# A new table of engine orders, with another order of the first loads and of the head, in an eight-core attention and delta-rule kernel

## The chip, the cores and the metric

The kernel runs as one program on the 8 cores of one Trainium2 chip, cores 0 to 3 on one die and 4 to 7 on the other. The time is the device time in microseconds (us) of the slowest core. On a core, TensorE (PE) multiplies, VectorE (DVE), ScalarE (ACT) and GpSimd (POOL) do the elementwise work, and the queue of SyncE (SP) starts nearly all transfers. PE can load weights (PEld) beside a matmul.

## The reference

One layer over 1024 tokens with model width 1024. Two branches, both fed by one projection of the normed input, are merged by gates:

```python
h = rms_norm(x, norm_w)
qa, ka, va, za, qb, kb, vb, zb, ab, bb, gate = split(h @ w_in)
ya = diff_attention(qa, ka, va, ...) * silu(za)     # 4 heads, two softmax maps subtracted, causal in chunks of 64
ob = gated_deltanet(qb, kb, vb, ab, bb, ...)        # short conv, l2 norm, chunked delta rule with decay
yb = rms_norm(ob) * silu(zb)
merged = sigmoid(gate_a) * (ya @ w_up_da) + sigmoid(gate_b) * (yb @ w_up_gdn)
out = x + merged @ w_out
```

All of it is float32.

## The kernel before

**Tiling.** Each core computes the output of its own 128 rows. Keys, values and the state of the delta rule need the earlier rows too, so each core projects 1024 rows (its own are the last, zero rows stand in front where there are fewer). x comes as 8 tiles of 128 rows, x0 to x7, through `load_x` (L666, the tile prints as `kv`, whose memory it shares). A weight comes as slabs of 128x512 through `load_slab` (L675).

**A float32 product in three matmuls.** Each operand is split in a rounded high part and the rest: ScalarE makes `w_hi` (`split_hi`, L860) and `h_hi` (`round_h`, L885), VectorE makes `h_lo` (`rest_of_h`, L1780), and the rest of a slab, `w_lo`, is made by GpSimd (`split_lo`, L756) for some slabs and by VectorE (L1985) for most. For the last third of the weights the same parts are called `w_late_hi` (L868) and `w_late_lo` (GpSimd L762, VectorE L1991). PE then runs high x high, high x rest and rest x high.

**The head.** A tile of x is squared and summed (ScalarE L878, or VectorE L1749), GpSimd raises the mean to the power -1/2 (`row_pow`, L766), VectorE scales the tile (L1774 for a whole one, L1772 for the first half of x2, x3 and x7, whose second half ScalarE scales, L893 and L913), and PE transposes it in 8 blocks (L1263, 128x128 each). When block column n of four tiles is transposed, ScalarE makes `h_hi` of n and VectorE `h_lo` of n. x0 to x3 give the first eight n, x4 to x7 the second eight. The second half is transposed among matmuls of the first job (`rest_of_x`, which waits until x4 to x6, and later x7, are scaled). `first_slab` runs the first slab of the first job as the `h_lo` come ready.

**Order.** PE works through a list of jobs (`ORDER`), counted in units of one 128x512 matmul: KB0 is the first (units 0 to 96: keys of the delta rule, tokens 0 to 511), then ab, VB0, KB1, VB1, KA0 and so on; qB stands at 744 to 776, kT7 (transposes of conv'd keys of tile 7) follows it, upA ends the stream at 1145, and the job "out" (L1718, L1719, L1723) ends the program. Everything else has a place in the table `AT`, in tenths of a unit: for PE its small steps among the matmuls, for ScalarE, VectorE and GpSimd all their steps. Only the order within an engine follows from the places; when a step runs is decided by semaphores. GpSimd's steps include `s` (`s_r`, L837, the power for the l2 norm of the delta keys of tiles 5, 6, 7), `Vd` (L789) and the carry of the state (`Sg`, L795).

**The end.** Each of four heads of the attention output is normed (`o_sq` on ScalarE L1202, `a_mean` on VectorE L2008, `a_pow` on GpSimd L833, `a_rows` on VectorE, `y_own` L2014), transposed and multiplied (upA, L1507). `gate_b` (L2021, 128x512 twice) multiplies the gates with the other branch, `gate_a` (L2029, four times 128x256) with this one, and `merge` (L2036, writing `prob_c`) adds them; PE transposes the sums (L1712), they are split (L1229, L2041), and the last product runs.

Of the kernel before, what the change touches and what calls it, by code (L numbers as in the profile page):

```python
# [24 lines left out]
P = 128  # L25
# [20 lines left out]
POOL_SPLITS = 8  # L46
BATCHES, U_RING, ROW_RING = [(0, 4), (4, 6), (6, 8)], 5, 3
# [26 lines left out]
class Job:  # L74
# [3 lines left out]
    def __init__(self, kind, arg, start, units, slabs, banks):  # L78
# [20 lines left out]
    "POOL lo": [613, 649],  # L99
    "POOL ab": [754],  # L100
    "POOL clear": [1321],
    "POOL kp": [2354, 4358, 8816],
    "POOL Vd": [3893, 4507, 5405, 7422],
    "POOL carry": [4141, 4441, 5123, 6085, 6790, 7123],
    "POOL s": [5138, 5358, 5443, 6012, 6717, 7063, 7253, 7375, 8205],
    "POOL late_lo": [8641, 8761, 9240, 9260, 9298, 9404, 9646, 9672, 9729, 9901, 9954, 10009, 10153, 10223, 10243, 10295, 10493,
        10545, 10808, 10896, 11102, 11251, 11307, 11373, 11541, 11620, 11688, 11767],
    "POOL own_lo": [9075],
    "POOL o_pow": [9174],
    "POOL yb_lo": [9838],  # L110
    "POOL a_pow": [10472, 10631, 10995, 11207],
# [10 lines left out]
    "ACT ab": [1167, 1288],
    "ACT ab_tok": [1319],
    "ACT ab_exp": [1401],
    "ACT k_sq": [1551, 1941, 1986, 2009, 3987, 4068, 4102, 4183],
    "ACT cum": [1629],
    "ACT decays": [1916],
    "ACT kp_rows": [2320, 4294],
    "ACT kp": [2342, 4355, 8107],
    "ACT decay": [2346, 2656, 2814, 3039, 4434, 4607, 4873, 5511],  # L130
    "ACT quads": [2703, 2906, 2992, 3128, 4569, 4709, 5564, 5706],
    "ACT k_tail": [2729, 3602, 4149, 4768, 5137, 5470, 7094],
    "ACT v_in": [3324, 4082, 4340, 4902, 5350, 5741, 7648, 8502],
    "ACT Yc": [3825, 3885, 3993, 4259, 4431, 4802, 5365, 5435, 5452, 7125, 7398, 7637],
    "ACT Xd": [3871, 4464, 5440, 7510],
    "ACT Vc": [3977, 4012, 4654, 4842, 5443, 5651, 7484, 7773],
    "ACT v_new": [4047, 4356, 4971, 5227, 6257, 6867, 7908, 9000],
    "ACT s": [5118, 5134, 5178, 5371, 6378, 6408, 6452, 6489, 8084],
    "ACT s_sq": [5125, 5294, 5376, 5395, 6430, 6484, 6631, 6923, 8133],
    "ACT z": [5446, 9396],  # L140
    "ACT kT": [5478, 5500, 5539, 6522, 7787, 7841, 7952, 8043, 9186],
    "ACT v": [7358, 7386, 7418, 7448, 8978, 9044, 9139, 9162],
    "ACT own_decay": [7380],
    "ACT qB": [7733, 7755, 7757, 7779],
    "ACT q_sq": [8020],
    "ACT late_hi": [8611, 8634, 8731, 9021, 9209, 9233, 9250, 9257, 9275, 9290, 9369, 9505, 9643, 9645, 9648, 9656, 9681, 9807,
        9829, 9863, 9885, 9908, 9971, 10100, 10122, 10194, 10217, 10222, 10224, 10227, 10229, 10249, 10271, 10302, 10348, 10583,
        10767, 10800, 10866, 10888, 11071, 11148, 11187, 11211, 11236, 11260, 11307, 11488, 11511, 11566, 11589, 11612, 11635,
        11658, 11682, 11705],
# [184 lines left out]
def hybrid_block(nc, x, mask, norm_w, w_in, da_q_gain, da_k_gain, da_lambda, da_out_gain, conv_w,  # L334
                 gdn_a_log, gdn_dt_bias, gdn_norm_w, w_up_da, w_up_gdn, w_out, out):
    ctx = ExitStack()
    with ctx:
# [326 lines left out]
        def _(sp):  # L664
# [1603 lines left out]
```

## Time and profile before

| | us |
|---|---|
| three timed runs | 380.56, 387.34 (median), 402.2 |
| the profiled execution | 383.32 |
| its span on the slowest core, core 3 | 381.5 |
| spans of the eight cores, 0 to 7 | 377.3, 374.3, 375.1, 381.5, 378.4, 376.2, 375.0, 377.8 |
| PE busy on core 3 | 364.9 (96%) |
| VectorE, ScalarE, GpSimd busy | 270.3 (71%), 231.3 (61%), 105.0 (28%) |

The execution is 1.8 us longer than the longest span. The cores don't talk to each other, so the slowest one alone sets the time. PE is nearly always busy; the rest of this document is about the few us in which it isn't, or in which it runs slowly.

### The profile page before, as it was taken

The page shows a single profiled execution, that of the slowest core. Times are in us where ns is not written, and L with a number is a line of the kernel's source. Part 1 is how long each engine was busy: PE and PEld are TensorE (multiplying, and loading weights), DVE is VectorE, ACT ScalarE, POOL GpSimd, SP SyncE. Part 2 cuts the span into 40 slices and gives each one's busy share as a digit, 9 for nine tenths or more (in the row PEclk, how much of TensorE's full clock was granted, in tenths as well). Part 3 has the DMA queues.
Part 4 walks back from the last instruction along what each step waited for, and adds up shares of the span by engine and source line. Part 5 has one row for each costly group of instructions (what it writes and reads, how often), then busy time and mean ns, then how long its engine had stood idle before and what let it go on. Part 6 is the DMA issues. An engine that isn't in the chain of part 4 may idle for free.

```text
span 381.5 us, 7385 instructions; the slowest of 8 cores (374.3 to 381.5 us)
## 1 busy us (share of the span) xinstructions
PE 364.9 (96%) x2688; PEld 288.9 (76%) x2688; DVE 270.3 (71%) x690; ACT 231.3 (61%) x528; POOL 105.0 (28%) x91
## 2 busy tenths in 40 slices
PE   0899999999999999999999999999999999999986
PEld 0687668777787778888788888789888757778655
DVE  2668789569999797899844953733845268978785
ACT  2777663666856695766676252345834576996560
POOL 2554000030000216103410302440023273564652
PEclk9999999999999999999958999999999999999999
DMA  7966253732435033226513413407795358667771
GB/s 202 270 189 135 67 82 80 146 62 75 118 80 129 10 82 78 68 57 138 167 32 83 107 34 83 112 12 211 180 262 193 96 194 270 214 213 229 232 263 55
DMA packets 27307, 50.62 MB, mean 133 GB/s; under 512 B 3760, under 2 KB 4232, under 8 KB 27272
## 3 DMA queue, kind: packets, MB, share of 16 engines
q1 hardware_dynamic: 26056, 48.04, 45.8%
q10 hardware_dynamic: 1216, 2.12, 3.0%
q8 instruction: 21, 0.34, 0.4%
q14 instruction: 14, 0.11, 0.1%
HBM read 49.61 MB, written 0.54 MB: 131 GB/s over the span
## 4 chain that ended last, share of the span: by engine, by line
PE 81%; DVE 8%; DMA 4%; ACT 2%; SPq 2%; issue 2%; ACTq 0%; DVEq 0%
PE PS L1354 8%; PE PS L1358 8%; PE PS L1356 8%; PE PS L1413 6%; PE PS L1338 4%; PE PS L1336 4%; PE PS L1334 4%; DMA kv<-in_x 4%; PE PS L1403 3%; PE PS L1695 2%; PE PS L1378 2%; PE PS L1597 2%; PE PS L1390 2%; PE PS L1605 2%; PE PS L1462 2%; PE PS L1419 2%
## 5 line engine op out<-in xcount | busy, mean ns | idle before, releaser
L860 ACT ACTIVATE w_hi<-w_raw 128x512 fp32r<-128x512 f32 x62 | 38.5, 628 | 26.6 <-PE PS L1358 22.9
L1985 DVE TENSOR_TENSOR w_lo<-w_raw,w_hi 128x512 fp32r<-128x512 f32 x56 | 38.0, 685 | 17.6 <-ACT w_hi L860 17.5
L762 POOL TENSOR_TENSOR w_late_lo<-w_late,w_late_hi 128x512 fp32r<-128x512 f32 x28 | 38.4, 1393 | 30.5 <-ACT w_late_hi L868 30.5
L1354 PE MATMUL PS<-w_hi,h_hi 128*128 128x512 f32 x112 | 44.9, 401 | 0.0
L1358 PE MATMUL PS<-w_hi,h_lo 128*128 128x512 f32 x112 | 44.9, 401 | 0.0
L1356 PE MATMUL PS<-w_lo,h_hi 128*128 128x512 f32 x112 | 44.6, 398 | 0.0
L837 POOL TENSOR_TENSOR s_r<-s_ss,neg_half 128x8 f32<-128x8 f32 x9 | 17.0, 1884 | 80.7 <-DVE s_ss L1931 80.6
L1848 DVE SCALAR_TENSOR_TENSOR kv<-pre,half_conv,kv 128x512 f32<-128x512 f32 x48 | 35.2, 746 | 3.5 <-ACT kv L964 3.1
L868 ACT ACTIVATE w_late_hi<-w_late 128x512 fp32r<-128x512 f32 x56 | 31.7, 628 | 0.1
L1334 PE MATMUL PS<-h_hi,w_hi 128*128 128x512 f32 x76 | 30.4, 400 | 0.4 <-DVE w_lo L1985 0.4
L1338 PE MATMUL PS<-h_hi,w_lo 128*128 128x512 f32 x76 | 30.7, 404 | 0.0
L1336 PE MATMUL PS<-h_lo,w_hi 128*128 128x512 f32 x76 | 30.1, 396 | 0.0
L1991 DVE TENSOR_TENSOR w_late_lo<-w_late,w_late_hi 128x512 fp32r<-128x512 f32 x28 | 26.0, 955 | 5.6 <-ACT w_late_hi L868 5.6
L1354 PEld LDWEIGHTS PS<-w_hi,h_hi 128*128 128x128 f32 x112 | 21.4, 191 | 4.8 <-issue 0.8
L1356 PEld LDWEIGHTS PS<-w_lo,h_hi 128*128 128x128 f32 x112 | 21.3, 190 | 4.2
L1358 PEld LDWEIGHTS PS<-w_hi,h_lo 128*128 128x128 f32 x112 | 21.2, 189 | 4.1
L789 POOL TENSOR_TENSOR V<-VX,quad_of 128x1024 f32<-128x1024 f32 x4 | 8.3, 2087 | 42.2 <-DVE VX L2182 42.2
L1336 PE MATMUL PS<-h_lo,w_early 128*128 128x512 f32 x48 | 19.6, 407 | 0.0
L1334 PE MATMUL PS<-h_hi,w_early 128*128 128x512 f32 x48 | 19.4, 405 | 0.0
L1338 PE MATMUL PS<-h_hi,w_early 128*128 128x512 f32 x48 | 19.0, 395 | 0.0
L1263 PE MATMUL PS<-ident,kv 128*128 128x128 f32 x64 | 11.4, 332 | 6.5 <-DVE kv L1774 5.7
L1334 PEld LDWEIGHTS PS<-h_hi,w_hi 128*128 128x128 f32 x76 | 14.3, 188 | 3.5 <-DVE w_lo L1985 0.8
(321 smaller groups left out, 906.1 us busy)
## 6 DMA issues: line engine op xcount, KB each, us to landing
w_raw<-in_w_in SPq DMA_DIRECT2D x92, 256.0 KB, 3.6
w_late<-in_w_in SPq DMA_DIRECT2D x18, 512.0 KB, 5.0
kv<-in_x SPq DMA_DIRECT2D x8, 512.0 KB, 9.4
w_late<-in_w_out SPq DMA_DIRECT2D x8, 512.0 KB, 5.3
grow<-g_dram ACTq DMA_DIRECT2D x8, 256.0 KB, 3.7
w_late<-in_w_up_gdn SPq DMA_DIRECT2D x4, 512.0 KB, 5.7
w_late<-in_w_up_da SPq DMA_DIRECT2D x4, 512.0 KB, 5.3
key_mask<-in_mask SPq DMA_DIRECT2D x1, 512.0 KB, 5.2
```

Source lines behind the costliest of these rows:

```text
L762: pool.tensor_tensor(late_lo(s), place, late_hi(m).bitcast(F32), ALU.subtract).then_inc(late_lo_ready.sem, 1)
L860: act.activation(hi, place, ACT.Copy).then_inc(w_hi_ready.sem, 1)
L868: act.activation(late_hi(m), place, ACT.Copy).then_inc(late_hi_ready.sem, 1)
L1334: pe.matmul(bank, hi[:, cols], h_hi[:, k, toks], start=k == 0, stop=False)
L1336: pe.matmul(bank, hi[:, cols], h_lo[:, k, toks], start=False, stop=False)
L1338: mm = pe.matmul(bank, lo[:, cols], h_hi[:, k, toks], start=False, stop=k == NK - 1)
L1354: pe.matmul(bank, h_hi[:, k, toks], hi, start=k == 0, stop=False)
L1356: pe.matmul(bank, h_hi[:, k, toks], lo, start=False, stop=False)
L1358: mm = pe.matmul(bank, h_lo[:, k, toks], hi, start=False, stop=k == NK - 1)
L1848: dve.scalar_tensor_tensor(out=dst, in0=window(tap), scalar=half_conv[:, channel, tap:tap + 1], in1=dst, op0=ALU.mult, op1=ALU.add).then_i ...
L1985: dve.tensor_tensor(lo, slab_place(s)[0], hi.bitcast(F32), ALU.subtract).then_inc(w_lo_ready.sem, 1)
L1991: dve.tensor_tensor(late_lo(s), slab_place(s)[0], late_hi(m).bitcast(F32), ALU.subtract).then_inc(late_lo_dve_ready.sem, 1)
```

## The change

Four parts. (1) SP issues slabs 3 and 4 ahead of x4, then x4, x5, slab 5, x6, slab 6, x7, slab 7. (2) The rounding of slab 0 goes from ScalarE to VectorE, and ScalarE, VectorE and GpSimd have another order of their head steps. (3) PE gets nine matmuls on a constant (`keep_streaming`) before the first transposes, two and one more between them, and repeats six transposes; and the first three slabs are worked off together (`first_slabs`) instead of the first alone. (4) All places in `AT` are new. Nothing else is computed.

```diff
 AT = {
-    "POOL lo": [613, 649],
+    "POOL lo": [570, 790],
...
-    "DVE gate_b": [10987, 11083],
-    "DVE gate_a": [11404, 11417, 11449, 11481],
-    "DVE merge": [11435, 11467, 11499, 11540],
+    "DVE gate_b": [11453, 11455],
+    "DVE gate_a": [11456, 11457, 11460, 11461],
+    "DVE merge": [11458, 11459, 11462, 11463],
...
             for t in range(4):
                 load_x(t)
-            for s in range(3):
+            for s in range(RAW_RING):
                 load_slab(s)
             for t in range(4, NT):
                 load_x(t)
-                load_slab(t - 1)
+                if t > 4:
+                    load_slab(t)
...
             pool.wait_ge(x_scaled.sem, x_scaled.at(3))
-            for s in range(3):
+            for s in range(4):
                 split_lo(s)
             row_pow(4)
+            split_lo(4)
             row_pow(5)
-            split_lo(3)
             row_pow(6)
-            split_lo(4)
+            split_lo(5)
             row_pow(7)
-            split_lo(5)
...
-            split_hi(0)
             for n in range(2):
                 round_h(n)
+            act.wait_ge(w_hi_ready.sem, w_hi_ready.at(0))
             split_hi(1)
             for n in range(2, 4):
                 round_h(n)
             split_hi(2)
-            square_rows(5)
             round_h(4)
             split_hi(3)
+            round_h(5)
+            round_h(6)
+            split_hi(4)
+            round_h(7)
+            square_rows(5)
             square_rows(6)
-            round_h(5)
-            split_hi(4)
+            split_hi(5)
             square_rows(7)
-            round_h(6)
-            split_hi(5)
-            round_h(7)
+            split_hi(6)
...
-            def first_slab(job, s, toks):
+            def first_slabs(job, toks):
+
+                def high(c, k):
+                    pe.wait_ge(w_hi_ready.sem, w_hi_ready.at(SLABS[job.slabs[k]].split))
+                    pe.wait_ge(h_lo_ready.sem, h_lo_ready.at(max(c, k)))
+                    hi, bank = split_place(SLABS[job.slabs[k]].split)[0], bank_for(job.banks[c])
                     for part in (h_hi, h_lo):
-                        pe.matmul(bank, hi[:, c * P:(c + 1) * P], part[:, 0, toks], start=part is h_hi, stop=False)
+                        pe.matmul(bank, hi[:, c * P:(c + 1) * P], part[:, k, toks], start=k == 0 and part is h_hi, stop=False)
                         yield
...
+                for step in range(HEADS):
+                    for k in range(min(step, FIRST_SLABS)):
+                        yield from high(step, k)
+                    if step < FIRST_SLABS:
+                        for c in range(step + 1):
+                            yield from high(c, step)
+                    for k in range(min(step, FIRST_SLABS)):
+                        for c in range(HEADS):
+                            if max(c, k + 1) == step:
+                                yield from low(c, k)
...
+            def keep_streaming(n):
+
+                for _ in range(n):
+                    pe.matmul(PS[:, 0, 3 * P:4 * P], ident[:, :], ident[:, :], start=True, stop=True)
+
+            keep_streaming(9)
             for t in range(4):
...
+                keep_streaming((2, 1, 0, 0)[t])
...
+            place, loaded, turn, _ = slab_place(0)
+            dve.wait_ge(loaded.sem, loaded.at(turn))
+            dve.tensor_copy(split_place(0)[0], place).then_inc(w_hi_ready.sem, 1)
             for n in range(4):
                 rest_of_h(n)
+            rest_of_h(4)
+            rest_of_h(5)
             square_rows(4)
             mean_square(4)
```

The order of PE's first instructions, before. `x_scaled` and `x_scaled_act` are the marks that VectorE and ScalarE set when a tile of x is scaled; the x8 groups are one tile each.

```order
L1520 MATMUL PS<-ident,h_own 128x8 [waits norm_loaded,consts_ready]
L1263 MATMUL PS<-ident,kv 128x128 [waits x_scaled]
L1263 MATMUL PS<-ident,kv 128x128 x7
L1263 MATMUL PS<-ident,kv 128x128 [waits x_scaled]
L1263 MATMUL PS<-ident,kv 128x128 x7
```

And now, in the changed kernel.

```order
L1526 MATMUL PS<-ident,h_own 128x8 [waits norm_loaded,consts_ready]
L1531 MATMUL PS<-ident 128x128 x9
L1258 MATMUL PS<-ident,kv 128x128 [waits x_scaled]
L1258 MATMUL PS<-ident,kv 128x128 x7
L1531 MATMUL PS<-ident 128x128 x2
L1258 MATMUL PS<-ident,kv 128x128 [waits x_scaled]
L1258 MATMUL PS<-ident,kv 128x128 x7
L1531 MATMUL PS<-ident 128x128
```

Matmuls that wait for nothing but the first constants now stand ahead of the first tile's transposes, and among them.

GpSimd around the end of the delta rule's recurrence, before (`s_r` are the powers of tiles, `V` the last `Vd`, `Sg` carries).

```order
L837 TENSOR_TENSOR s_r<-s_ss,neg_half 128x8
L795 TENSOR_TENSOR Sg<-S,egl 128x512
L837 TENSOR_TENSOR s_r<-s_ss,neg_half 128x8 x2
L789 TENSOR_TENSOR V<-VX,quad_of 128x1024
L837 TENSOR_TENSOR s_r<-s_ss,neg_half 128x8
```

And the same stretch now.

```order
L832 TENSOR_TENSOR s_r<-s_ss,neg_half 128x8
L784 TENSOR_TENSOR V<-VX,quad_of 128x1024
L790 TENSOR_TENSOR Sg<-S,egl 128x512
L832 TENSOR_TENSOR s_r<-s_ss,neg_half 128x8 x4
```

The powers of tiles 5, 6 and 7 now all stand behind the last `V` and a carry.

VectorE at the end, before: from the norm of the last head to the merges.

```order
L2021 SCALAR_TENSOR_TENSOR gates<-gates,scratch 128x512
L2008 TENSOR_SCALAR o_ms<-o_ss,l_sq 128x1
L1991 TENSOR_TENSOR w_late_lo<-w_late,w_late_hi 128x512
L2014 SCALAR_TENSOR_TENSOR y_own<-o_raw,o_r,z 128x128
L1991 TENSOR_TENSOR w_late_lo<-w_late,w_late_hi 128x512
L2029 SCALAR_TENSOR_TENSOR gates<-gates,PS 128x256 x2
L2036 TENSOR_TENSOR prob_c<-gates 128x256
L2029 SCALAR_TENSOR_TENSOR gates<-gates,PS 128x256
L2036 TENSOR_TENSOR prob_c<-gates 128x256
```

And now.

```order
L2028 TENSOR_SCALAR o_ms<-o_ss,l_sq 128x1
L2011 TENSOR_TENSOR w_late_lo<-w_late,w_late_hi 128x512
L2034 SCALAR_TENSOR_TENSOR y_own<-o_raw,o_r,z 128x128
L2041 SCALAR_TENSOR_TENSOR gates<-gates,scratch 128x512
L2011 TENSOR_TENSOR w_late_lo<-w_late,w_late_hi 128x512
L2041 SCALAR_TENSOR_TENSOR gates<-gates,scratch 128x512
L2049 SCALAR_TENSOR_TENSOR gates<-gates,PS 128x256 x2
L2056 TENSOR_TENSOR prob_c<-gates 128x256 x2
```

Both `gate_b` moved from ahead of the last `y_own` to between it and the first `gate_a`, and the second merge goes ahead of the third `gate_a`.

## Rows read from the trace of the kernel before

**Rows 1.** Span and mean granted clock of the two slowest cores.

```profile
core 3: 381.5 us, clock 0.987
core 4: 378.4 us, clock 1.000
```

**Rows 2.** Waits of PE on core 3: us in total, times, longest.

```profile
PE PS L1263 <- DVE kv L1774: 5.7, 1, 5.7
...
PE PS L1308 <- DVE h_lo L1780: 1.2, 2, 0.9
PE PS L1263 <- DVE kv L1772: 0.8, 1, 0.8
...
PE PS L1334 <- DVE w_lo L1985: 0.4, 1, 0.4
```

**Rows 3.** Timeline of core 4, PE: transposes in its head.

```profile
14.34 3.67 PE L1263 MATMUL PS<-ident,kv 128*128 128x128 f32 x16 [2.08 <-DVE kv L1772]
```

**Rows 4.** Timeline of core 3: transposes of x4 to x7 among the matmuls of KB0.

```profile
30.68 0.33 PE L1263 MATMUL PS<-ident,kv 128*128 128x128 f32 x1 [0.76 <-DVE kv L1772]
...
34.27 1.03 PE L1263 MATMUL PS<-ident,kv 128*128 128x128 f32 x8
```

**Rows 5.** Core 3, 189 to 200 us: PE, PEld, DVE, ACT, POOL busy, PEclk, DMA share, GB/s.

```profile
189.00:200.00 11.00, 10.45 (x134) 9.22 (x134) 6.05 (x15) 7.33 (x18) 3.01 (x2) 0.64 0.12 29
```

**Rows 6.** Timeline of core 3's head: start, duration, engine, line, count, idle before.

```profile
12.23 1.04 DVE L1772 TENSOR_SCALAR kv<-kv,row_r 128x512 f32<-128x512 f32 x2
...
14.90 1.27 ACT L885 ACTIVATE h_hi<-PS,vec 128x512 fp32r<-128x512 f32 x2 [0.82 <-PE PS L1263]
...
15.62 1.41 DVE L1780 SCALAR_TENSOR_TENSOR h_lo<-PS,vec,h_hi 128x512 fp32r<-128x512 f32 x2 [2.35 <-ACT h_hi L885]
...
16.52 0.47 PE L1308 MATMUL PS<-h_hi,w_hi 128*128 128x512 f32 x1 [0.89 <-DVE h_lo L1780]
...
20.25 0.39 PE L1334 MATMUL PS<-h_hi,w_hi 128*128 128x512 f32 x1
...
22.97 0.39 PE L1334 MATMUL PS<-h_hi,w_hi 128*128 128x512 f32 x1
```

**Rows 7.** Timeline of core 3, ScalarE: the square of x6.

```profile
24.05 1.06 ACT L878 ACTIVATE sq_junk<-kv 128x1024 f32<-128x1024 f32 x1 [2.36 <-DMA kv<-in_x]
```

**Rows 8.** Timeline of core 3 at the end.

```profile
358.40 0.31 ACT L1202 ACTIVATE act_junk_a<-o_raw 128x128 f32<-128x128 f32 x1
...
360.01 4.22 POOL L762 TENSOR_TENSOR w_late_lo<-w_late,w_late_hi 128x512 fp32r<-128x512 f32 x3
...
360.08 1.35 DVE L2014 SCALAR_TENSOR_TENSOR y_own<-o_raw,o_r,z 128x128 f32<-128x128 f32 x1 [0.44 <-POOL o_r L833]
...
361.36 1.75 DVE L1991 TENSOR_TENSOR w_late_lo<-w_late,w_late_hi 128x512 fp32r<-128x512 f32 x1
...
364.47 0.75 DVE L2029 SCALAR_TENSOR_TENSOR gates<-gates,PS 128x256 f32<-128x256 f32 x2 [1.36 <-PE PS L1507]
```

**Rows 9.** Groups of VectorE instructions by line: `gate_b`.

```profile
L2021 DVE SCALAR_TENSOR_TENSOR gates<-gates,scratch 128x512 f32<-128x512 f32 x2 | 1.4, 680 | 0.0
```

**Rows 10.** Timeline of core 3: GpSimd's `Sg`, `s_r`, `V`, and VectorE's scaling of tile 7.

```profile
244.48 1.03 POOL L795 TENSOR_TENSOR Sg<-S,egl 128x512 f32<-128x512 f32 x1
...
250.81 1.64 POOL L837 TENSOR_TENSOR s_r<-s_ss,neg_half 128x8 f32<-128x8 f32 x1 [2.23 <-DVE s_ss L1931]
...
252.41 1.90 POOL L789 TENSOR_TENSOR V<-VX,quad_of 128x1024 f32<-128x1024 f32 x1
...
255.65 0.69 DVE L1937 TENSOR_TENSOR pre<-pre,s_r 128x512 f32<-128x512 f32 x1
```

**Rows 11.** The eight loads of x on core 3, from issue to landing.

```profile
DMA to landing us min/median/max: 5.3/9.4/16.2
```

**Rows 12.** Timeline of core 3, SP: the issues of x6 and of x7.

```profile
7.72 0.69 SPq L666 DMA_DIRECT2D kv<-in_x  x1
...
15.90 0.45 SPq L666 DMA_DIRECT2D kv<-in_x  x1
```

More of the change, by code:

```diff
@@ L46 @@
 POOL_SPLITS = 8
+FIRST_SLABS = 3
 BATCHES, U_RING, ROW_RING = [(0, 4), (4, 6), (6, 8)], 5, 3
@@ L98 @@
 AT = {
-    "POOL lo": [613, 649],
[L100 to L107, printed above, removed]
@@ L122 @@
[L122 to L133, printed above, removed]
@@ L134 @@
[L134 to L149, printed above, removed]
@@ new lines @@
+    "POOL ab": [900],
+    "POOL clear": [1400],
+    "POOL kp": [2390, 4370, 9402],
+    "POOL Vd": [3930, 4240, 5370, 7490],
+    "POOL carry": [4450, 4590, 5331, 6380, 6670, 7530],
+    "POOL s": [5330, 5400, 5430, 6300, 6710, 7560, 7590, 7670, 9400],
+    "POOL late_lo": [9401, 9405, 9406, 9407, 9408, 9450, 9580, 9620, 9670, 9920, 9970, 10110, 10180, 10240, 10310, 10520, 10590, 10670,
+        10810, 10880, 11451, 11452, 11453, 11454, 11455, 11456, 11457, 11458],
+    "POOL own_lo": [9403],
@@ new lines @@
+    "DVE first": [3260, 4850, 6090],
+    "DVE col": [3350, 3400, 3460, 3510, 3570, 3590, 3620, 3650, 3680, 3710, 3730, 3740, 3750, 3770, 4860, 4910, 4911, 4930, 4982, 5080,
+        5110, 5111, 5150, 5180, 5200, 5220, 5240, 5270, 6180, 6181, 6320, 6350, 6420, 6450, 6470, 6500, 6570, 6660, 6720, 6761, 6820, 6840],
+    "DVE spread": [3810, 3980, 5290, 6850],
+    "DVE X0": [3830, 4030, 5300, 6910],
+    "DVE updX": [3900, 4246, 5340, 7450],
+    "DVE V32": [3910, 4247, 5350, 7460],
+    "DVE cornX": [3970, 4530, 5430, 7660],
@@ new lines @@
+    "DVE carried": [4120, 4561, 4990, 5370, 6630, 7160, 8160],
+    "DVE rest": [4243, 4761, 5230, 5540, 6770, 7811, 9403],
+    "DVE s": [5301, 5320, 5401, 6260, 6510, 7190, 7220, 7630, 9402],
+    "DVE s_scale": [5371, 5440, 5460, 6380, 7680, 7700, 7701, 7710, 9406],
+    "DVE z": [6190, 9520],
+    "DVE decayed_q": [8290],
+    "DVE intra": [8530],
+    "DVE late_lo": [9404, 9405, 9410, 9411, 9670, 9671, 9690, 9720, 9740, 9770, 10070, 10080, 10100, 10200, 10490, 10510, 10770, 10790,
+        10830, 10900, 11451, 11454, 11464, 11468, 11469, 11471, 11472, 11473],
@@ L711, in _ @@
             sp.dma_start(gain_rows[:, 1, :], gdn_norm_w.broadcast_to([P, P])).then_inc(gain_loaded.sem, 16)
-            for s in range(NT - 1, FIRST_LATE - 4):
+            for s in range(NT, FIRST_LATE - 4):
                 if s == JOBS["KA1"].slabs[0]:
@@ L915, in _ @@
                 round_h(n)
-            for s in range(6, 8):
-                split_hi(s)
+            split_hi(7)
             for n in range(NK + 4, 2 * NK):
@@ L1321, in channels @@
                 for k, s in enumerate(job.slabs):
-                    if first and k == 0:
-                        yield from first_slab(job, s, toks)
+                    if first and k < FIRST_SLABS:
+                        if k == 0:
+                            yield from first_slabs(job, toks)
                         continue
@@ L1527, in _ @@
                         pe.wait_ge(norm_ready.sem, 1)
+                        for earlier in (0, 1, 2, 0, 1, 2):
+                            transpose_x(n, earlier)
                     mm = transpose_x(n, t)
```

146 lines of the change are left out of this document (72 added, 74 removed), and 52 rows, old and new, of the table AT.

## The prediction

> **What bounds the kernel now.** I read the spans first. The slowest core is core 3 with 381.5 us, core 4 comes next with 378.4, and core 3 is the only one whose mean clock falls short, at 0.987 [rows 1]. All sums here are made against this one execution: 383.32 us, which is the span and 1.8 us around it. It lies between the fastest timed run, 380.56, and the median, 387.34; the third, 402.2, is far off. A change of under 2% (7.7 us) is what a measurement of this kernel can hardly tell from none.
>
> Next come PE's busy time, 96% of the span, and its list of waits [rows 2]. It is short. Of the first wait, 5.7 us until the first tile of x is scaled, nothing can go: the change leaves loading, squaring and scaling of x0 to x3 as they are. The waits that can go are 1.2 us for `h_lo`, 0.8 us for the second half of x, and 0.4 us for a `w_lo`, 2.4 us together. So whatever the new table does, it can give little: PE is in line nearly everywhere. What can be had besides are stretches in which PE is busy but slow. There are two. In the head, 16 transposes took 3.67 us on core 4 [rows 3], 0.23 each, while eight of x's second half took 1.03 us with their tails [rows 4], 0.13 each at most. That is the half clock (1.2 GHz against 2.4 GHz) at the kernel's start. And from 189 to 200 us core 3's granted clock was 0.64 [rows 5]: 0.36 x 11 = 4.0 us, with a little more just behind that stretch, about 5 us in all. Core 4 had nothing of the kind. No term below claims this, but a run without it is a rival.
>
> **Part A, matmuls on a constant ahead of the transposes.** On core 3 x3's first half was scaled at 12.23 + 1.04 = 13.27, and yet `h_hi` could start only at 14.90, since PE still had transposes of x2 and x3 to do, at the slow pitch [rows 6]. At full clock x3's first block would be transposed at 13.4, and the first `h_hi` could start at 13.6. From there the chain is `h_hi` 0.64 (half of 1.27), `h_lo` 0.7 (half of 1.41) and about 0.2 to the matmul, which gives 15.1 to 15.2 in place of 16.52: at best 1.4 earlier. The clock must have risen before 12.8 for this. The nine matmuls fall inside the wait of 5.7 [rows 2], so they cost nothing; but at the slow pitch they are over after 9 x 0.218 = 2.0 us, and PE is idle again until the first tile is there. If they don't raise the clock, the three dummies among the transposes and the six repeats cost: PE works in order, and x3's 8 transposes and 6 repeats at the slow pitch (14 x 0.218 = 3.05; 3.67 for 16, the last with a tail) from about 14.5, just ahead of the 14.90, put the first matmul at 17.5, 1.0 later. I take a value between the ends, nearer to the gain, because the transposes of x0 and x1 come ahead of x3's too, and on core 3 the matmuls from 16.52 on already ran quick: **-0.9**.
>
> The Trainium skill (TensorE: Matmul & The Clock Gate, on the clock gate) says that warming up is a matter of time and not of a number of matmuls, and that the same kernel warms at different moments from run to run. By that rule the term differs from core to core, between the two ends, and the sum stays where it is.
>
> **Part B, three slabs in a triangle.** The first slab's 12 matmuls took 20.25 - 16.52 = 3.73 us [rows 6]. At the pitch of the next twelve (22.97 - 20.25 = 2.72, 0.227 each) they are worth 2.72, so 1.0 went into waiting for `h_lo` and into slow matmuls. With slabs 1 and 2 interleaved there are 8 matmuls to do as soon as the second `h_lo` is there, 1.8 us, longer than the 0.7 that a further `h_lo` takes. A small wait ahead of the second `h_lo` stays, 0.2: **-0.8**. It needs `w_hi` of slabs 1 and 2 early. ScalarE makes the first between `h_hi` 1 and 2 as before, and slab 0's rounding now costs VectorE 0.7 while it would only wait for `h_hi` (2.35 idle): nothing. If A fails, all `h_lo` of the first slabs are there when the matmuls start, B gives its 1.0 in full, and A and B together come out at 0.
>
> **Part C, x's second half.** PE waited 0.76 for x7 amid the transposes [rows 4]. These now stand at units 73 to 85 rather than 52 to 68, more than 3 us later in the stream (16 x 0.227 = 3.6), of which A and B take back 1.7. So about 2 us more room against a wait of 0.8: **-0.8**. The squares of x5, x6 and x7 stand later on ScalarE, behind the first eight roundings of h; x6's starts when x6 lands, which was at 24 us before [rows 7] and which I put at 24 to 25.2 now (see D and the rivals).
>
> **Part D, the new loads' order.** Slabs 3 and 4 go ahead of x4. Before the first wait of the SP queue the same 512 KB tiles and slabs are in flight as now, except that x6 now stands behind slab 5, which waits for a free place. Cost 0 as long as x6 lands by about 25.8 (its square, the slab rounding behind it on ScalarE, and then the first `w_lo` needed on PE). See the rivals.
>
> **Part E, the end.** Before, VectorE was idle 1.36 us ahead of the first `gate_a`, which waited for PE [rows 8]. Now both `gate_b`, 0.68 each [rows 9], stand after the last `y_own`, with a `w_late_lo` between. Beside GpSimd's `w_late_lo` (three in 4.22) VectorE's took 1.75 and `y_own` 1.35 [rows 8]. In the bad case the chain from 361.36 is 1.75 for the first `gate_b`, then 1.8 for the `w_late_lo`, 0.68: 365.5, and the first `gate_a` comes 1.0 late, with nothing behind it to absorb that, as PE runs without a gap from the first output matmul on. In the good case the head's norm comes 0.7 earlier, because ScalarE now squares directly behind the PV copy (358.40 before [rows 8]), and GpSimd's third `w_late_lo` waits for ScalarE's `w_late_hi`, which now stands behind the last yT; then `gate_a` waits for PE as before, and the second merge comes one `gate_a` earlier (0.37, half of 0.75 [rows 8]), of which PE can use a part. I follow the order of the instructions to the good case: **0**, between -0.4 and +1.0.
>
> The Trainium skill (SBUF — State Buffer, on its two separate sides) says that VectorE's operations with two inputs in SBUF and GpSimd's share a port pair as an exclusive lock, held for a whole instruction. The long rows above (1.35 and 1.75 beside GpSimd) agree with it. By that rule `gate_b` is exposed too, and the bad case is what it would give with GpSimd busy throughout.
>
> **Part F, the rest of the table.** The number of instructions is the same outside the head, and PE waits hardly at all there. What can be gained is the 0.4 for a `w_lo` and a few gaps of 0.2 to 0.3 that are as short; what can be lost is any step that became late. I followed the densest places. The tightest is GpSimd's chain ahead of kT7: `V`, a carry and three powers stand in one row, 1.90 + 1.03 + 3 x 1.64 = 7.9, with the wait for `V`'s input 0.8 and the scaling on VectorE 0.69 behind it: 9.4 (up to 9.8 with a power of 2.0) [rows 10]. PE reaches kT7 after the 32 units of qB, 7.3 us, and the small steps of solve and carry among them, some 3 us by my estimate: 10.3 or a little more. It fits by under 1 us. **0**, between -0.9 and +2.
>
> **Sum**: -0.9 - 0.8 - 0.8 + 0 + 0 + 0 = -2.5, so 383.3 - 2.5 = **380.8 us**.
>
> **The rivals.**
>
> *The clock doesn't rise earlier.* For it: the dummies end long before the transposes. Against it: in every core the clock did rise within the transposes. A and B together give 0, C remains: 382.5.
>
> *No spell of slow clock in the middle.* Only one core of eight lost clock by it [rows 1, 5], and the changed kernel keeps PE as busy as before, so it may be absent or on another core. Then core 4 is the slowest, 378.4 [rows 1]; it gets A in full (its x3 came late, its 16 transposes in one run of 3.67), -1.4, and B, -0.8, and had no wait in C: 376.2 + 1.8 = 378.0; with the small waits of F gone, 376.5 to 378.
>
> *The waits of VectorE for GpSimd come back as time.* For it: VectorE's `w_late_lo` took 1.75 beside GpSimd [rows 8]. Against it: VectorE isn't the bound anywhere, PE waits for it 2.4 us in all [rows 2]. Worth the small gaps of F and nothing beyond: -0.9 to -1.6, about 379.4.
>
> *GpSimd's chain is late at kT7.* If the small steps on PE are shorter than I think, the wait is up to 9.8 - 7.3 = 2.5: 383.3. It decides when they are under 2.5 us.
>
> *Slower: x6 lands late.* The longest of the eight loads of x took 16.2 us from issue to landing [rows 11]. x6 was issued at 7.7 us [rows 12] and is now queued behind slab 5's wait for a place, which was over when x7 was issued, at 15.9. If its load then takes 16.2, it lands at 32, 6.2 us after the 25.8 at which ScalarE's next rounding is due, and PE stands for that: 380.8 + 6.2 = 387.0. With a median load of 9.4 it lands at 25.2, just in time. The point is 25.8.
>
> *A second slow spell, or a longer one.* +5: 385.8.
>
> **How the numbers follow.** The forecast's case, 379.5 to 382.2, 0.45; clock not earlier 0.14; no slow spell 0.14; small waits gained 0.09; GpSimd's chain 0.07; x6 late 0.07; a further slow spell 0.04. The range of 375.5 to 387 leaves out about 2 in 10 with the unforeseen on both sides. Faster by over 2% means below 375.6: only half of the case without a slow spell, joined with F's gain, reaches there: 0.08. Slower by over 2% (above 391.0) needs x6 late and a slow spell, or a stall that I haven't seen: 0.05. Within 2%: 0.87.
>
> **What the changed profile would show.** A: the first matmul of KB0 at 15.2 to 15.6 on core 3, and transposes of x2 and x3 at under 0.13 each. B: 36 matmuls from there to the fourth slab in 8.2 to 8.5 us. C: no wait of PE for scaled x other than the first; ScalarE's square of x6 starts by 25. E: the first `gate_a` waits for PE again. F: no wait of PE above 0.5 us between 30 and 360 us, and the powers of tiles 5 to 7 done before kT7. The prediction is wrong if PE shows a new wait of over a microsecond in the middle, if x6 lands after 26, or if the slow spell moves.

## The result, and the profile after

| | before | changed |
|---|---|---|
| timed runs | 20 | 20 |
| median, us | 383.42 | 384.76 |
| lowest, us | 380.17 | 381.41 |
| profiled execution, us (span) | 383.32 (381.5) | 382.83 (380.8) |

The ratio of the changed kernel to the kernel before is 1.0064, with a 95% interval of 1.0033 to 1.0094 (comparisons leave out executions in which one die was disturbed): about 2.4 us slower, where 2.5 us faster was forecast. The two profiled executions alone would say 0.5 us faster; the timed runs decide.

The spans and clocks of the changed kernel's cores, to be read against [rows 1]:

```profile
core 0: 380.8 us, clock 0.982
core 1: 373.5 us, clock 1.000
core 2: 379.4 us, clock 0.982
core 3: 376.5 us, clock 0.995
core 4: 373.4 us, clock 1.000
core 5: 376.8 us, clock 0.995
core 6: 378.5 us, clock 0.986
core 7: 374.9 us, clock 0.999
```

A core at full clock is *faster* than before: 373.4 to 374.9, where the seven cores of before that kept the clock had 374.3 to 378.4. But three cores of eight lost clock in the middle, and two a little in the head. The 15 timed executions of the changed kernel that the comparison keeps are 120 core executions (one core in one execution). Of these 64 had a clock under 0.99, two to seven cores each time; the 50 at 0.998 or more had a median of 374.75 us, the 38 near 0.982 one of 380.4. Of the kernel before, timed beside the experiments, only 26 of 512 had one under 0.99. The slowest core was a slowed one in all 15. Time is set by the slowest core, so what the fast ones gained is not seen.

PE's waits on core 0, as [rows 2]:

```profile
PE PS L1526 <- DMA h_own<-in_norm_w: 3.9, 1, 3.9
PE PS L1666 <- issue: 1.7, 1, 1.7
PE PS L1258 <- DVE kv L1788: 0.8, 1, 0.8
PE PS L1258 <- DVE kv L1790: 0.7, 1, 0.7
PE PS L1460 <- DVE prob_c L1995: 0.6, 1, 0.6
PE PS L1513 <- ACT yT L1228: 0.4, 1, 0.4
PE PS L1728 <- DVE prob_c L2056: 0.3, 1, 0.3
PE PS L1302 <- DVE h_lo L1796: 0.2, 1, 0.2
```

The waits for `w_lo` and for x7 are gone. Two are new: 0.6 for `prob_c` L1995, and 1.7 for "issue", that is for nothing that the profile shows. The second is where it matters. L1649, L1657 and L1666 are small steps of the delta rule's solve (Y4, X4 and Y5 of the second pair of tiles), made of 64, 64 and 32 matmuls of 32x32. The rows of PE between 116 and 123 us on core 0:

```profile
116.59 0.73 PE L1649 MATMUL PS<-VX,U 32*32 32x16 f32 x64
...
117.91 0.72 PE L1657 MATMUL PS<-Y,VX 32*32 32x16 f32 x64
...
119.68 0.59 PE L1666 MATMUL PS<-VX,U 32*32 32x32 f32 x25
121.95 0.31 PE L1666 MATMUL PS<-VX,U 32*32 32x32 f32 x7 [1.68 <-issue]
```

The step of 32 stops after 25 and goes on 1.7 us later. On the seven other cores the stop stands at the same instruction, 0.65 to 1.03 us long. Then the clock of core 0, in four stretches (busy PE, PEld, DVE, ACT, POOL, then PEclk, DMA share, GB/s):

```profile
117.00:121.00 4.00, 3.28 (x131) 2.30 (x121) 2.57 (x5) 0.98 (x2) 1.46 (x1) 1.00 0.64 137
121.00:123.00 2.00, 1.04 (x10) 0.68 (x10) 0.00 (x0) 0.69 (x3) 0.84 (x1) 1.00 0.02 5
123.00:130.00 7.00, 7.00 (x72) 5.28 (x71) 5.12 (x9) 3.51 (x7) 0.00 (x0) 0.52 0.01 2
130.00:137.00 7.00, 7.00 (x33) 6.06 (x33) 2.85 (x5) 2.79 (x8) 0.00 (x0) 0.51 0.16 37
```

PE waits for part of 119 to 122, and from 123 to 137 it is granted 0.52: the half clock, 1.2 GHz, for 13.7 us, with PE never idle. Cores 2 and 6 show the same from 121.1 us (for 13.7) and 123.2 us (for 10.2). A stretch of 13.7 costs a core about 6 us.

The head did come earlier. On core 0, as [rows 6]:

```profile
12.20 2.68 PE L1258 MATMUL PS<-ident,kv 128*128 128x128 f32 x22 [0.83 <-DVE kv L1788]
...
12.98 0.42 DVE L1812 CAST w_hi<-w_raw 128x512 fp32r<-128x512 f32 x1
13.49 1.26 ACT L880 ACTIVATE h_hi<-PS,vec 128x512 fp32r<-128x512 f32 x2 [0.19 <-PE PS L1258]
...
14.21 1.41 DVE L1796 SCALAR_TENSOR_TENSOR h_lo<-PS,vec,h_hi 128x512 fp32r<-128x512 f32 x2 [0.81 <-ACT h_hi L880]
...
15.11 0.47 PE L1302 MATMUL PS<-h_hi,w_hi 128*128 128x512 f32 x1 [0.24 <-DVE h_lo L1796]
```

22 transposes take 2.68 us, 0.12 each, and the first matmul stands at 15.11. But on cores 3 and 5 the clock rose early and fell back just when it was needed; this is core 3:

```profile
11.74 0.39 PE L1531 MATMUL PS<-ident 128*128 128x128 f32 x2
14.14 3.76 PE L1258 MATMUL PS<-ident,kv 128*128 128x128 f32 x22 [2.02 <-DVE kv L1788]
17.56 0.77 PE L1302 MATMUL PS<-h_hi,w_hi 128*128 128x512 f32 x1
```

In the table below "first" is the start of the first matmul of KB0, "to ab" the time from there to the job ab, "rest" from ab to the end, read from the timelines of the eight cores; means, and in "rest" only cores without a fall of the clock behind ab. In the profiles a clock under 0.99 goes with 10 us or more at one half.

| kernel | first | to ab | rest (cores) | cores with a fall behind 40 us | timed core executions under 0.99 |
|---|---|---|---|---|---|
| before | 16.29 | 27.61 | 332.5 (7) | 1 | 26 of 512 |
| changed | 15.70 | 26.15 | 332.6 (5) | 3 | 64 of 120 |
| e2 middle old | 15.58 | 26.15 | 334.6 (8) | 0 | 6 of 96 |
| e3 middle new | 16.26 | 27.51 | 335.2 (2) | 6 | 22 of 80 |
| e4 no dummies | 16.53 | 26.14 | 332.4 (7) | 1 | 3 of 72 |
| e5 no dummies, shifted | 17.43 | 26.14 | 333.2 (1) | 7 | 12 of 16 |
| e6 nine ahead | 15.60 | 26.13 | 332.4 (8) | 0 | 2 of 48 |
| e8 no dummies, end old | 15.89 | 26.15 | 331.3 (8) | 0 | 0 of 40 |
| e12 nine ahead, end old | 15.97 | 26.14 | 331.4 (8) | 0 | 1 of 40 |

"First" is the least certain column: the same head without dummies gave 16.53, 16.16, 15.89 and 16.01 in e4, e7, e8 and e11.

At the end the order of VectorE came out as in the good case of part E (core 0):

```profile
360.15 1.75 DVE L2041 SCALAR_TENSOR_TENSOR gates<-gates,scratch 128x512 f32<-128x512 f32 x1
361.82 0.68 DVE L2011 TENSOR_TENSOR w_late_lo<-w_late,w_late_hi 128x512 fp32r<-128x512 f32 x1
362.43 0.68 DVE L2041 SCALAR_TENSOR_TENSOR gates<-gates,scratch 128x512 f32<-128x512 f32 x1
363.81 0.75 DVE L2049 SCALAR_TENSOR_TENSOR gates<-gates,PS 128x256 f32<-128x256 f32 x2 [0.71 <-PE PS L1513]
```

The first `gate_a` waits for PE, now 0.71 instead of 1.36 [rows 8]. The other new wait is visible on core 1:

```profile
326.67 4.21 POOL L758 TENSOR_TENSOR w_late_lo<-w_late,w_late_hi 128x512 fp32r<-128x512 f32 x3
328.61 1.05 DVE L1990 SCALAR_TENSOR_TENSOR coef<-l_sum,neg_lam,coef 128x1 f32<-128x1 f32 x1
329.70 2.26 DVE L1995 SCALAR_TENSOR_TENSOR prob_c<-prob,coef 128x1024 f32<-128x1024 f32 x1
...
332.01 1.10 PE L1460 MATMUL PS<-ident,prob_c 128*128 128x128 f32 x8 [0.64 <-DVE prob_c L1995]
```

A VectorE step on one element per partition takes 1.05 us while GpSimd works beside it, and PE waits 0.64 to 0.66 us for `prob_c` on every core.

### The profile page after: what moved, and what is told of

Its sections match the earlier page's. It is cut to its first block, busy times and chain, and to the rows that moved or that the text cites. A ratio compares the mean times of both kernels' runs of the same rounds, so it can differ in the third digit from the quotient of the medians.

```text
span 380.8 us, 7455 instructions; the slowest of 8 cores (373.4 to 380.8 us)
## 1 busy us (share of the span) xinstructions
PE 368.4 (97%) x2718; PEld 293.7 (77%) x2718; DVE 281.0 (74%) x691; ACT 231.8 (61%) x527; POOL 106.1 (28%) x91
## 4 chain that ended last, share of the span: by engine, by line
PE 89%; DVE 4%; DMA 2%; issue 2%; ACT 2%; SPq 0%; ACTq 0%; DVEq 0%
PE PS L1360 8%; PE PS L1362 8%; PE PS L1364 8%; PE PS L1340 8%; PE PS L1342 7%; PE PS L1344 7%; PE PS L1419 4%; PE PS L1409 3%; DMA kv<-in_x 2%; PE PS L1396 2%; PE PS L1621 2%; PE PS L1384 2%; PE PS L1580 2%; PE PS L1425 2%; PE PS L1627 2%
## 5 line engine op out<-in xcount | busy, mean ns | idle before, releaser
L758 POOL TENSOR_TENSOR w_late_lo<-w_late,w_late_hi 128x512 fp32r<-128x512 f32 x28 | 40.2, 1458 | 10.0 <-ACT w_late_hi L863 10.0
L832 POOL TENSOR_TENSOR s_r<-s_ss,neg_half 128x8 f32<-128x8 f32 x9 | 15.9, 1768 | 82.8 <-DVE s_ss L1951 82.8
L1342 PE MATMUL PS<-h_lo,w_hi 128*128 128x512 f32 x68 | 28.6, 421 | 0.0
L1340 PE MATMUL PS<-h_hi,w_hi 128*128 128x512 f32 x68 | 28.6, 421 | 0.0
L2011 DVE TENSOR_TENSOR w_late_lo<-w_late,w_late_hi 128x512 fp32r<-128x512 f32 x28 | 26.9, 997 | 2.2 <-ACT w_late_hi L863 2.1
L1344 PE MATMUL PS<-h_hi,w_lo 128*128 128x512 f32 x68 | 28.1, 414 | 0.0
L1796 DVE SCALAR_TENSOR_TENSOR h_lo<-PS,vec,h_hi 128x512 fp32r<-128x512 f32 x16 | 11.4, 747 | 6.9 <-ACT h_hi L880 6.9
L1340 PEld LDWEIGHTS PS<-h_hi,w_hi 128*128 128x128 f32 x68 | 13.4, 197 | 3.7 <-issue 1.0
```

Source lines behind the costliest of these rows:

```text
L758: pool.tensor_tensor(late_lo(s), place, late_hi(m).bitcast(F32), ALU.subtract).then_inc(late_lo_ready.sem, 1)
L1340: pe.matmul(bank, hi[:, cols], h_hi[:, k, toks], start=k == 0, stop=False)
L1342: pe.matmul(bank, hi[:, cols], h_lo[:, k, toks], start=False, stop=False)
L1344: mm = pe.matmul(bank, lo[:, cols], h_hi[:, k, toks], start=False, stop=k == NK - 1)
L2011: dve.tensor_tensor(late_lo(s), slab_place(s)[0], late_hi(m).bitcast(F32), ALU.subtract).then_inc(late_lo_dve_ready.sem, 1)
```

## The experiments

Two theories stood at the start. **T, the table:** small steps bunched at units 412 to 420 (Y4, X4, Y5 of pair 1 were at 417, 436 and 443 before) bring the stop, and the stop brings the fall of the clock. **H, the head:** the early rise of the clock, or the dummies, makes it fall later.

**e1: the new head with the old table.**

```diff
 AT = {
-    (all places of the changed kernel)
+    (all places of the kernel before)
```

> The changed kernel (new load order, new head, dummies, three slabs at once) with the whole table AT of the kernel before. Theory T (the table): in the changed kernel the small 32x32 steps Y4, X4 and Y5 of the second pair of tiles stand together at units 412 to 420, PE has an idle gap of 0.7 to 1.7 us there, and in 3 of 8 cores the granted clock falls to one half for 10 to 14 us just behind it; the head is a gain. Then this kernel has no fall of the clock near 121 us, keeps the earlier start, and is 1 to 3 us faster than before (ratio 0.992 to 0.997). Theory H (the head): the falls come from the earlier rise of the clock, or from what the dummies do, and the table is innocent. Then falls of the clock in 3 to 5 cores per run stay, and the ratio stays at 1.004 to 1.008.

Measured: ratio 1.0019, 0.9984 to 1.0053; spans 377.1 to 380.8. No core fell near 121 us, as T wants, but the gain didn't come: the ratio is outside what either theory expected. The old table has the transposes of x's second half at units 52 to 68, where x5 to x7 aren't scaled yet in the new order of loads and squares: from the first matmul to ab it took 27.8 to 32.3 us, and the clock fell to one half behind these waits, at 31 to 32 us, on cores 2 to 5 (3.4 to 6.8 us). Head and table belong together here; e1 couldn't part them cleanly.

**e2: units 380 to 500 alone as before.**

```diff
-    "PE Y4": [3870, 4120, 5330, 7020],
-    "PE X4": [3890, 4150, 5332, 7440],
-    "PE Y5": [3930, 4200, 5370, 7500],
+    "PE Y4": [3820, 4170, 5330, 7020],
+    "PE X4": [3840, 4360, 5332, 7440],
+    "PE Y5": [3880, 4430, 5370, 7500],
...
```

> The changed kernel, with the steps at units 380 to 500 alone put back to their places of before, on all engines (so Y4, X4, Y5, V5 of the second pair are at 417, 436, 443, 456 instead of 412, 415, 420, 444). Theory T: the gap on PE at 120 us and the falls of the clock behind it go, and the ratio to before is 0.990 to 0.997. Theory H: falls as often as in the changed kernel, ratio 1.004 to 1.008. A third: something else of the new table (units beyond 500) brings falls elsewhere, then part of the loss stays.

Measured: 0.9977, 0.9937 to 1.0017, lowest 379.98 (changed: 381.41), just above the 0.990 to 0.997 that T expected. All eight cores at 0.998 or more, no stop near 120 us. Against H: the head and its dummies are all in it. But "rest" rose to 334.6, by 2.0: the old places bring a wait of 0.8 at 116 us on all cores; what the other 1.2 are wasn't followed.

**e3: the converse, units 380 to 500 of the kernel before as in the changed one.**

```diff
-    "PE Y4": [3820, 4170, 5360, 7100],
-    "PE X4": [3840, 4360, 5380, 7260],
-    "PE Y5": [3880, 4430, 5430, 7390],
+    "PE Y4": [3870, 4120, 5360, 7100],
+    "PE X4": [3890, 4150, 5380, 7260],
+    "PE Y5": [3930, 4200, 5430, 7390],
...
```

> The kernel before, with the steps at units 380 to 500 alone at their places of the changed kernel, on all engines; head and loads as before. Theory T: a gap of 0.6 to 1.7 us appears on PE between the blocks of Y5 near 125 us, the clock falls to one half behind it in 2 to 5 of 8 cores per run, and the kernel is slower than before, ratio 1.005 to 1.015. Theory H: same as before, 0.998 to 1.002, no falls there.

Measured: 1.0069, 1.0035 to 1.0103, as T expected; H, that the new head is needed for the falls, is refuted a second time. The stop stands in the step right behind Y5 on cores 1, 3, 5 and 7 (0.65 to 1.06 us), and cores 1, 3 and 5 fall at 127 to 130 us for 7 to 10 us. Two others fall at 192 us, where core 3 fell in the kernel before, and core 0 at 101 us behind a gap of 2.05, an ordinary wait for `w_lo`.

**e4: without the dummies.**

```diff
-            keep_streaming(9)
...
-                        for earlier in (0, 1, 2, 0, 1, 2):
-                            transpose_x(n, earlier)
...
-                keep_streaming((2, 1, 0, 0)[t])
```

> The changed kernel without keep_streaming and without the six repeated transposes (18 matmuls on nothing fewer, computation the same). If the dummies raise the clock early: the clock rises at 13 to 18 us as in the kernel before, x3's transposes are slow, and undisturbed cores are 1 to 2 us longer than in the changed kernel (374.4 median there). Theory H with the dummies as cause: the falls of the clock near 121 us go. Theory T: they stay, 3 to 5 cores per run, and the ratio to before is 1.007 to 1.013.

Measured: 0.9944, 0.9904 to 0.9984, lowest 377.96. The surprise of the study: T had the falls stay, and they nearly went, with the table untouched. That is what H with the dummies as its cause expected; e5 decides between it and what follows.

```profile
core 5: 381.4 us, clock 0.987
```

One core of eight fell, and it is the only one with such a stop, of 0.69 us, not in Y5 but in the step behind it, 29 matmuls further on:

```profile
124.13 0.50 PE L1667 MATMUL PS<-VX,Y 32*32 32x32 f32 x19
125.32 0.28 PE L1667 MATMUL PS<-VX,Y 32*32 32x32 f32 x7 [0.69 <-issue]
```

Core 0 does Y4, X4 and Y5 in the same bunch, without it:

```profile
117.54 0.73 PE L1640 MATMUL PS<-VX,U 32*32 32x16 f32 x64
...
118.86 0.73 PE L1648 MATMUL PS<-Y,VX 32*32 32x16 f32 x64
...
120.63 0.69 PE L1657 MATMUL PS<-VX,U 32*32 32x32 f32 x32
```

So bunching alone isn't enough, nor is the burst of small matmuls by itself. T had to be mended: without the dummies every later PE instruction stands earlier in the stream. How much earlier is not the 18 of the program. The 12 products of constants ran as 24 matmuls, here on core 0 of the changed kernel, and with the six repeats that makes 30:

```profile
L1531 PE MATMUL PS<-ident x24: 274/421/582, 4.1 to 11.1; 128*128 128x128 f32 x24
```

So the page counts 2718 matmuls on PE in the changed kernel and 2688 in e4. The changed kernel's DMA view has a queue of its own for instructions:

```profile
q8 instruction: 22, 0.36, 0.4%
```

0.36 MB in 22 packets is 16 KB each, and they come one by one through the program (21 in e4). **Theory I:** the stop is PE out of instructions at a boundary between such pieces, in a place where it uses them up fastest.

**e5: e4, with the 18 instructions given back in another shape.**

```diff
+            for _ in range(18):
+                pe.matmul(PS[:, 0, 3 * P:3 * P + 16], ident[:, :], ident[:, 0:16], start=True, stop=True)
             for t in range(4):
                 pe.wait_ge(x_scaled.sem, x_scaled.at(t))
```

> The kernel without dummies (e4) with 18 matmuls of 16 columns on a constant ahead of the first transposes, in PE's idle time: they do next to nothing, but every later PE instruction stands at the same number in the instruction stream as in the changed kernel. Theory I (instruction supply): PE's idle gap between the blocks of Y5 of the second pair is a place where PE has run out of instructions (blocks of 64, 64 and 32 small matmuls in under 5 us, and a boundary of the 16 KB pieces in which the instructions arrive), so its place depends on the instruction's number: the gap of 0.6 to 1.7 us comes back on 6 to 8 cores near 121 us, with it falls of the clock in 2 to 4 of 8 cores, and the ratio to before goes from 0.994 to 1.001 to 1.006. Rival A (activity of the dummies or the early clock is what matters): as e4, ratio 0.992 to 0.997, a gap in 1 core of 8 or none.

Measured: the stop is back in Y5 on all eight cores, 0.63 to 1.73 us, and with it the falls, on six of eight:

```profile
core 0: 384.5 us, clock 0.982
core 1: 379.1 us, clock 0.995
core 2: 382.8 us, clock 0.982
core 3: 385.3 us, clock 0.982
core 4: 384.7 us, clock 0.982
core 5: 376.2 us, clock 1.000
```
```profile
122.81 0.50 PE L1659 MATMUL PS<-VX,U 32*32 32x32 f32 x19
124.98 0.58 PE L1659 MATMUL PS<-VX,U 32*32 32x32 f32 x13 [1.68 <-issue]
```

Only two timed runs can be compared, too few for a ratio; the lowest was 386.26 against 379.22 of before. The step of Y5 now stops after 19 matmuls, six earlier than in the changed kernel. That is the padding's true size: the 18 ran as 36 matmuls (the page counts 2724), six more than the 30 taken out, so the expectation's "same number" was off by six, and the stop moved by just these six. The time is more than expected: the 18 also put the first matmul off, 17.43 against 15.9 to 16.5 in the kernels with this head and no dummies. The clock here rose at 13.8 to 16.8 us, as late as in the kernel before, so an early clock is no cause of the falls. Theory I holds where the expectation's rival A, the activity of the dummies, doesn't.

With the true sizes all stops fall into line. Counted in PE's stream of matmuls, the stop near 121 us has 712 matmuls ahead of it on all eight cores of the changed kernel and of e5, 711 in e4, e6, e8, e9 and e12, and 716 in e3, although what stands at that place differs. A second place has 1465 ahead of it (1469 in the kernel before and in e3), near 190 us; there core 3 of the kernel before stopped. The arrival can be seen as well. The trace has the start of each 16 KB piece; on core 0 of the changed kernel one starts at 119.54, none follows until 123.2, and PE goes on at 121.95, 2.41 us after the start. In all 50 stops of 0.3 us or more that the profile calls "issue", between 60 and 330 us in every traced run, PE went on 2.2 to 3.1 us after the start of a piece, with a median of 2.4.

**e6: the nine ahead alone.**

```diff
-                        for earlier in (0, 1, 2, 0, 1, 2):
-                            transpose_x(n, earlier)
...
-                keep_streaming((2, 1, 0, 0)[t])
```

> The changed kernel with the nine dummies ahead alone: the three among the transposes and the six repeats are left out. By theory I the stream is 9 matmuls shorter, the boundary falls 9 matmuls later, just behind Y5: gaps on fewer cores than in the changed kernel, ratio 0.995 to 1.003. For the head: if the nine raise the clock early, it rises at 6 to 12 us; without the three and the six PE has less to do between 10 and 15 us, so the clock falls back to one half in the head on more than 2 of 8 cores. If the three and six did nothing, on 2 of 8 as before.

Measured: 0.9939, 0.9902 to 0.9976. No fall behind 40 us, a short stop (0.60), in the step behind Y5, on core 0 alone. In the head the clock rose at 6.6 to 12.7 us and fell back on three cores (10.0 to 10.5 us, for 3.4); "first" is 15.60, against 16.53 without dummies. Over all runs of these heads (15.60, 15.34 and 15.97 in e6, e9 and e12; the four without dummies in the note above, 16.15 in the mean) nine are worth about 0.5 us. They run as 18, 12 fewer than in the changed kernel, and that takes the stop out of Y5. The ratio is better than expected.

**e7: e4 with the middle of before.** The diffs of e2 and e4 together.

> e4 and e2 together: no dummies, and the steps at units 380 to 500 at the places of before. If the bunching of Y4, X4 and Y5 is what makes the gap and the fall of the clock (theory T with I), this has neither near 121 us, and beats e4: ratio 0.989 to 0.994. If e4 has already taken the whole of it away by its position in the stream, and the spread steps are dearer elsewhere, it is equal to e4, 0.993 to 0.997.

Measured: 0.9984, 0.9945 to 1.0022. Not as good as e4's 0.9944, though the intervals overlap, and outside both expectations: the spread places cost their wait of 0.8 us at 116 us whatever the head. Core 1 fell for 3.4 us behind that wait, so an ordinary wait can bring a fall too. With the boundary elsewhere the new middle is the better one.

**e8: e4 with the end of before.**

```diff
-    "DVE lengths": [9990, 10071, 10970, 11090],
-    "DVE a_mean": [10072, 10480, 11040, 11450],
+    "DVE lengths": [9990, 10528, 10885, 11053],
+    "DVE a_mean": [10459, 10618, 10982, 11193],
...
```

> e4 with all places from unit 970 on as in the kernel before. In the changed kernel PE waits 0.64 us on all cores for prob_c of VectorE, which stands behind a w_late_lo and waits for GpSimd (a step on 128x1 took 1.05 us there), and in the kernel before it doesn't. If that is the end's only difference, this is 0.6 us faster than e4 on every core (clean cores from 373.5 to 376.1 go to 372.9 to 375.5), ratio 0.990 to 0.995. If the old order of gate_b and the merges cost more than that, it is equal to e4 or slower.

Measured: 0.9898, 0.9855 to 0.9940, lowest 376.87. The wait for `prob_c` is gone, "rest" is 331.3 instead of 332.4, and no core of eight fell. From one and the same matmul (at 347.2 us in e4, 345.9 in e8, core 0) to the end e4 takes 26.8 us and e8 27.0, so the gain lies ahead of the gates.

**e9: nine ahead and the end of before; e11: e8 again; e12: e9 again.** The edits are those of e6 and e8.

> e6 and e8 together: the nine dummies ahead alone, and all places from unit 970 on as before. The nine bring the clock up at 7 to 12 us on most cores, which in e6 put the first matmul 0.5 to 0.9 us earlier than in e4; the end gives 0.6 to 0.9. If the two add up: clean cores at 371.7 to 374.5, ratio to before 0.984 to 0.990, at or under e8 by up to 0.9 us. If the early clock falls back in the head as often as it helps, or the boundary of the instruction stream (9 matmuls nearer to Y5 than in e8) brings the gap on more cores, it is equal to e8 or slower.

> e8 again, unchanged, beside e9 and e10 on one chip: no dummies, end as before. If e8's 0.990 is a property of the kernel and not of its few undisturbed runs, it comes out at 0.986 to 0.994 again.

> e9 again, unchanged (nine dummies ahead, end as before), to get a ratio for it. In e9's profile six cores had spans of 371.4 to 374.4 us; e8's cores were at 372.3 to 374.9 in two profiles. If these spans hold, the undisturbed time is 374.4 + 1.9 = 376.3, the ratio to before 0.984 to 0.990. If the clock falls back in the head or near 121 us on some core in most runs, the slowest of eight is at 376 to 379 and the ratio 0.990 to 0.996, no better than e8.

Measured: e9, e10 and e11 have one, one and no timed run that can be compared, so they have no ratio; cores 0 to 5 of the profiles were at 371.4 to 374.4 (e9) and 372.3 to 374.8 (e11). e12, on another chip, came to 0.9906, 0.9872 to 0.9941, median 377.11, lowest 376.61, cores at 371.7 to 375.5. That is just outside the 0.984 to 0.990 expected if the two gains add up. e8 and e9 are the best versions, and no different within the interval; both beat the kernel before by 1%, and the changed one.

**e10: one slab ahead, as before.**

```diff
-FIRST_SLABS = 3
+FIRST_SLABS = 1
```

> e4 (no dummies) with the first slab alone as it was, FIRST_SLABS = 1, in place of three at once. If the three at once are worth the 0.8 us that the prediction gave them (part B), the time from the first matmul of KB0 to the job ab goes from 26.1 us to 26.8 to 27.2 and the ratio from 0.994 to 0.996 to 0.998. If the gain from there came from part C (the second half of x) alone, it stays at 26.1 and the ratio at 0.994.

Measured in the profile: from the first matmul to ab 26.25 us (26.22 to 26.28 on eight cores) against 26.14, with no ratio (see e9). Three slabs at once are worth 0.1 us, not 0.8. On core 2 the 12 matmuls of the first slab took 3.14 us, with one slab at a time, against 3.73 [rows 6]: 0.6 of what B counted on comes without the three slabs.

## Why the prediction was wrong

The direction was wrong because of one step of the prediction, **part F** with its rival *a second slow spell*. The prediction priced the rest of the table at 0, between -0.9 and +2, said "no wait of PE above 0.5 us between 30 and 360 us", and gave a further slow spell 0.04. It saw the half clock on core 3 [rows 5] and took it for chance. It isn't free chance: each of the 19 falls to the half clock between 40 and 330 us in all profiled executions began within 2.7 us of a gap of PE of 0.3 us or more. In 17 the gap was a stop at one of the two places in the stream, in two an ordinary wait (e3, e7). Core 3's own began 2.0 us behind a stop of 0.55 us in the third pair's Y5, which stood in the list of PE's waits before:

```profile
PE PS L1650 <- issue: 0.6, 1, 0.6
```

A gap doesn't always bring a fall: in the changed kernel all eight cores had the stop and three fell, and in the kernel before core 4 stopped for 0.83 us at the same place as core 3 and kept its clock. The new table made the stop general, by setting Y4, X4 and Y5 of pair 1 on the first place. The prediction never asked what PE did ahead of the fall. What the fall costs is near what the prediction said of it: 380.4 against 374.75 us, 5.7 for about 13.7 us at the half clock. The prediction's own sign of being wrong, a new wait of over a microsecond in the middle, is there on core 0 (1.68).

Step by step:

- **A**, -0.9, range -1.4 to +1.0. Right in mechanism, small in size: "first" went from 16.29 to 15.70, -0.6. Cores that kept the clock had 14.6 to 16.0, those where it fell back 17.6 and 18.3; both ends of the range are there, in one execution. The nine were to be over in 9 x 0.218 = 2.0 us; they ran as 18 and took 3.75 on core 0. The claim that they "cost nothing" was wrong in a way that no term had: they move the whole stream.
- **B**, -0.8: wrong, it is 0.1 (e10). **C**, -0.8: the wait for x7 is gone, as forecast; it was 0.76 on core 3 and 0 to 1.25 on the eight, 0.5 in the mean. B and C together gave 27.61 - 26.15 = 1.46 for 1.6 forecast, so the good sum owes something to luck. That the rest comes from ScalarE's new order (slab 0's rounding gone, the squares behind the roundings of h) fits the 3.14 of e10, but wasn't tried alone.
- **D**, 0: right. x6's square started at 23.20 us on core 0, before the 25.8 of the rival, and the longest of x's loads took 12.5 us there.
- **E**, 0: right for the order of `gate_b` and the merges; the waits of PE around them are 0.43, 0.32 and 0.23, 1.0 together as in the kernel before, and e4 and e8 agree (26.8 and 27.0). But the new places from unit 970 on also brought the wait for `prob_c`, 0.64, which the prediction didn't look for; e8 puts all of them together at about 1.1.
- The waits gained in F (for `w_lo` and two others, 0.9 together) and the new ones (0.64, and 0.65 to 1.01 in Y5) come to no gain on a core without a fall: 332.5 and 332.6. The chain ahead of kT7 was in time: GpSimd's last power ended at 251.7 on core 1, and PE began its kT transposes at 254.6.
- Of the rivals, *no spell* was the farthest off: it had 0.14, and in 15 executions it never happened.

The Trainium skill (TensorE: Matmul & The Clock Gate, on oscillation) warns that idle gaps of PE can throw its clock back to one half. The traces agree as far as every fall stands behind a gap; the gaps here were 0.31 to 2.05 us, and most of them brought no fall.

What is shown: with the count of matmuls kept, moving the steps takes the stop near 121 us and most falls away (e2) or brings them (e3); with the steps kept, a shorter stream takes them away (e4) and a longer one brings them back (e5). So the stop needs a burst of small matmuls at or just ahead of a fixed place of the stream, and the falls follow the stop. That PE waits there for a late piece of instructions is the reading that the 2.4 us bear out. It isn't proven to the last: without a stop the matmul at that place began as little as 1.9 us after the start of a piece (e10), sooner than in any stop. Open is why of equal stops some bring a fall and some don't.

## What to carry to other kernels

Before pricing a new order, look at what PE did in the microseconds ahead of every fall of its clock; a stop of 1 us there can cost 6, and on eight cores one unlucky core is enough. Bursts of many tiny matmuls use up instructions fastest: a wait that the profile calls "issue", at the same instruction on every core, moves when the number of instructions ahead of it changes, so even an edit in the head that hides perfectly can bring a stop 100 us later. When an edit that ought to be free changes the time, pad the stream back to its length with instructions that do nothing, and see whether the stop follows. Count the instructions in the trace and not in the program: here 12 products on constants ran as 24.

## What the runs showed that was not expected

- A stop inside a block of equal matmuls that wait for nothing: 0.63 to 1.73 us on 8 of 8 cores (e5), on none without the 36 tiny matmuls ahead (e4; there one core stops in the step behind).
- An early clock can be lost again within the head: in the changed kernel it rose at 5.9 to 12.5 us and on two cores was at one half again from 14.6 and 15.4 for 3.4 us, as x3's transposes began.
- A VectorE step on 128x1 took 1.05 us beside GpSimd, where the 128x1 reciprocal ahead of it took 0.15.
